# Weights of a hybrid trunk in transfers of four blocks, rows of 16 KB, from block 202 on

**Profiler page.** The page is one execution under the profiler, slowest core; times in us unless marked ns, Lnnn a source line. Parts: engine busy times, 40 slices in busy tenths (PEclk is TensorE's granted clock), DMA queues, the critical chain, the costliest instruction groups (busy, mean ns, idle before and its releaser), DMA issues.

```text
span 763.8 us, 8155 instructions; the slowest of 8 cores (760.9 to 763.8 us)
## 1 busy us (share of the span) xinstructions
PE 743.8 (97%) x3212; PEld 509.1 (67%) x3212; DVE 317.1 (42%) x430; ACT 257.1 (34%) x346; POOL 174.9 (23%) x84
## 2 busy tenths in 40 slices
PE   7999999999999999999999999999999999999986
PEld 6888788888888888888887445777644343653332
DVE  4676212443311334433567967888311211412101
ACT  5554222323221323243522993787300001321001
POOL 0055454454444444435323000000000100000000
PEclk9999999999999999999999999999999999999999
DMA  8994332322222221001395998999999999999993
GB/s 257 330 320 126 130 138 82 111 88 105 95 100 98 96 83 55 1 1 55 95 324 214 302 339 280 332 340 347 332 335 349 344 319 340 343 343 332 340 344 115
DMA packets 35797, 165.76 MB, mean 217 GB/s; under 512 B 4912, under 2 KB 5296, under 8 KB 25392
## 3 DMA queue, kind: packets, MB, share of 16 engines
q1 hardware_dynamic: 34512, 163.99, 63.8%
q10 hardware_dynamic: 1248, 1.25, 0.6%
HBM read 164.96 MB, written 0.26 MB: 216 GB/s over the span
## 4 chain that ended last, share of the span: by engine, by line
PE 89%; DMA 6%; DVE 3%; ACT 1%; issue 1%; SPq 0%; DVEq 0%; ACTq 0%
PE bank L1490 17%; PE bank L1491 16%; PE bank L1492 16%; PE bank L1575 9%; PE bank L1600 9%; PE bank L1587 5%; DMA raw_act<-weights_dram 4%; PE bank L1614 4%; PE bank L1650 4%; PE bank L1618 2%; DMA raw_early<-weights_dram 1%; DVE rounded_view L1243 1%; PE bank L1688 1%; PE bank L1690 1%; PE bank L1665 1%; PE bank L1538 1%
## 5 line engine op out<-in xcount | busy, mean ns | idle before, releaser
L1490 PE MATMUL bank<-hg_hi,w_hi 128*128 128x512 f32 x384 | 149.9, 390 | 0.0
L1492 PE MATMUL bank<-hg_hi,w_lo 128*128 128x512 f32 x384 | 149.4, 389 | 0.0
L1491 PE MATMUL bank<-hg_lo,w_hi 128*128 128x512 f32 x384 | 149.4, 389 | 0.0
L525 POOL TENSOR_TENSOR w_lo<-raw_early,w_hi 128x1024 fp32r<-128x1024 f32 x30 | 73.9, 2465 | 136.2 <-ACT w_hi L683 136.2
L525 POOL TENSOR_TENSOR w_lo<-raw_first,w_hi 128x1024 fp32r<-128x1024 f32 (+1 forms) x30 | 69.7, 2325 | 85.9 <-ACT w_hi L683 85.9
L1490 PEld LDWEIGHTS bank<-hg_hi,w_hi 128*128 128x128 f32 x384 | 72.1, 188 | 15.3 <-issue 0.2
L1491 PEld LDWEIGHTS bank<-hg_lo,w_hi 128*128 128x128 f32 x384 | 72.1, 188 | 15.2 <-issue 0.2
L1492 PEld LDWEIGHTS bank<-hg_hi,w_lo 128*128 128x128 f32 x384 | 72.1, 188 | 14.8
L1041 DVE TENSOR_TENSOR tmp<-bank,norms 128x512 f32<-128x512 f32 x44 | 30.0, 690 | 108.1 <-PE bank L1492 108.0
L1490 PE MATMUL bank<-act_hi,w_hi 128*128 128x512 f32 x176 | 68.6, 390 | 0.4 <-DVE act_lo L1110 0.4
L653 POOL TENSOR_TENSOR rs<-mean_sq,minus_half 128x1 f32<-128x1 f32 x6 | 4.7, 786 | 279.0 <-DVE mean_sq L1319 279.0
(11 more groups left out here) (260 smaller groups left out, 1031.7 us busy)
## 6 DMA issues: line engine op xcount, KB each, us to landing
raw_early<-weights_dram SPq DMA_DIRECT2D x63, 512.0 KB, 11.1
raw_hg<-weights_dram SPq DMA_DIRECT2D x20, 1024.0 KB, 14.3
raw_act<-weights_dram SPq DMA_DIRECT2D x20, 1024.0 KB, 12.7
raw_ring<-weights_dram SPq DMA_DIRECT2D x15, 1024.0 KB, 11.6
raw_first<-weights_dram SPq DMA_DIRECT2D x22, 512.0 KB, 3.3
raw_early<-weights_dram SPq DMA_DIRECT2D x10, 1024.0 KB, 13.8
raw_more<-weights_dram SPq DMA_DIRECT2D x17, 512.0 KB, 4.4
h<-weights_dram SPq DMA_DIRECT2D x8, 1024.0 KB, 13.6
```

The source lines that it names most:

```text
L525: unit.tensor_tensor(lo[:, cols], raw(b)[:, cols], hi[:, cols].bitcast(F32), ALU.subtract).then_inc(done, 1)
L1490: nc.tensor.matmul(dst, hi, x_hi[:, k, :], start=(k == 0), stop=False)
L1491: nc.tensor.matmul(dst, hi, x_lo[:, k, :], start=False, stop=False)
L1492: mm = nc.tensor.matmul(dst, lo, x_hi[:, k, :], start=False, stop=(k == k_tiles - 1))
```

**Starting point.**

| | before |
|---|---|
| median of 3 runs | 768.89 us |
| profiled execution, its own time | 765.94 us |
| its span, slowest core | 763.8 us (cores 760.9 to 763.8) |
| TensorE matmul busy | 743.8 us, 97% |
| VectorE, ScalarE, GpSimd busy | 317.1, 257.1, 174.9 us |
| moved by DMA | 165.76 MB, mean 217 GB/s |
| packets | 35797, under 8 KB 25392 |
| raw_hg, 20 transfers of 1024 KB, issue to landing | 14.3 us median |
| raw_ring, 15 transfers of 1024 KB | 11.6 us |
| h (the prefix places), 8 transfers of 1024 KB | 13.6 us |
| raw_early, 63 transfers of 512 KB | 11.1 us |

**Computes.**

```python
def swiglu(x, w_gu, w_down):
    g, u = jnp.split(x @ w_gu, 2, axis=-1)
    return (jax.nn.silu(g) * u) @ w_down

for layer in range(DEPTH):
    h = h + 0.5 * swiglu(rmsnorm(h, ffn_norm[layer, 0]), ffn_w_gu[layer, 0], ffn_w_down[layer, 0])
    hn = rmsnorm(h, mix_norm[layer])
    if layer < N_A_LAYERS:
        h = h + rg_lru_block(hn, lru_w_in[a], lru_conv_w[a], lru_conv_b[a], lru_gate_w[a],
                             lru_gate_b[a], lru_a_param[a], lru_w_out[a])
    else:
        h = h + swa_sink_attention(hn, k_band, v_band, valid, attn_w_q[b], attn_sinks[b],
                                   attn_w_o[b], pos)
    h = h + 0.5 * swiglu(rmsnorm(h, ffn_norm[layer, 1]), ffn_w_gu[layer, 1], ffn_w_down[layer, 1])
    if layer == N_A_LAYERS - 1:
        k_band, v_band, valid = shared_kv(h, kv_norm, w_kv, pos)
return rmsnorm(h, final_norm)
```

**Patch.** From block 202 on, four places that lie side by side are filled by one transfer of four blocks, if all four are free and were last taken at most FOUR_APART = 10 blocks apart. The four are the ring's slots 0 to 3 of one layer, four of hg, act or prefix, or the last four of early. Else the rule for pairs holds as before. The host writes such four blocks so that a partition's 16 KB lie together. The waits follow: one semaphore count for the transfer, and all its blocks wait for it.

```diff
-FIRST_PAIR = FFN[0]
-APART = 2
+FIRST_PAIR, FIRST_FOUR = FFN[0], FFN[1] + 40
+APART, FOUR_APART = 2, 10
...
+def four_of(place):
+
+    name, n = place
+    if name.startswith("slot"):
+        return [("slot" + str(slot), n) for slot in range(RING)]
+    first = n // 4 * 4 if name in ("hg", "act", "prefix") else RAW_EARLY - 4 if name == "early" else 0
+    return [(name, first + i) for i in range(4)] if first <= n and first + 4 <= len(RAW_PLACES[name]) else [place]
...
-        left = next((p for p in free if neighbours(p) == place), place)
-        right = neighbours(left)
-        if FIRST_PAIR <= b < N_BLOCKS - 3 and right in free and abs(freed[left] - freed[right]) <= APART:
-            places += [left, right]
-            seconds.append(b + 1)
-            freed[left], freed[right] = b, b + 1
-        else:
-            places.append(place)
-            freed[place] = b
-    return places, seconds
...
+        taken = [place]
+        for first, group, apart in ((FIRST_PAIR, pair_of(place), APART), (FIRST_FOUR, four_of(place), FOUR_APART)):
+            if (first <= b < N_BLOCKS - 1 - len(group) and len(group) > len(taken) and all(p in free for p in group)
+                    and max(freed[p] for p in group) - min(freed[p] for p in group) <= apart):
+                taken = group
+        groups[b] = len(taken)
+        for p in taken:
+            freed[p] = len(places)
+            places.append(p)
+    return places, groups
...
+LEADER = {b + n: b for b, size in GROUP.items() for n in range(size)}
...
-            def load_two(b):
-
-                wait_left_by_mixer(b)
-                wait_left_by_mixer(b + 1)
-                sp.dma_start(raw_two(b), weights[b:b + 2, :, :].rearrange("n p c -> (n p c)")
+            def load_group(b, size):
+
+                for n in range(size):
+                    wait_left_by_mixer(b + n)
+                sp.dma_start(raw_group(b, size), weights[b:b + size, :, :].rearrange("n p c -> (n p c)")
                              .rearrange("(p c) -> p c", p=P)).then_inc(raw_loaded[PLACE[b]], 16)
...
             def wait_loaded(b):
-                pe.wait_ge(raw_loaded[PLACE[b - (b in SECONDS)]], 16 * LOADS[b])
+                pe.wait_ge(raw_loaded[PLACE[LEADER[b]]], 16 * LOADS[b])
...
-    for b in SECONDS:
-        stream[b - 1:b + 1] = stream[b - 1:b + 1].transpose(1, 0, 2).reshape(2, P, BLK).copy()
+    for b, size in GROUP.items():
+        if size > 1:
+            stream[b:b + size] = stream[b:b + size].transpose(1, 0, 2).reshape(size, P, BLK).copy()
```

More of the change, by code:

```diff
@@ L140, with pair_of @@
 TAIL_TILE = FT - BLK // BAND
-FIRST_PAIR = FFN[0]
-APART = 2
-def neighbours(place):
+FIRST_PAIR, FIRST_FOUR = FFN[0], FFN[1] + 40
+APART, FOUR_APART = 2, 10
+def pair_of(place):
     name, n = place
     if name.startswith("slot"):
-        slot = int(name[-1])
-        return ("slot" + str(slot + 1), n) if slot % 2 == 0 else None
-    return (name, n + 1) if n % 2 == 0 and n + 1 < len(RAW_PLACES[name]) else None
+        slot = int(name[-1]) // 2 * 2
+        return [("slot" + str(slot), n), ("slot" + str(slot + 1), n)]
+    n = n // 2 * 2
+    return [(name, n), (name, n + 1)] if n + 1 < len(RAW_PLACES[name]) else [place]
+def four_of(place):
[4 more added lines that the diff above has]
+    return [(name, first + i) for i in range(4)] if first <= n and first + 4 <= len(RAW_PLACES[name]) else [place]
 def raw_places():
@@ L159, in raw_places @@
     freed = {place: before for place, (before, _) in windows.items()}
-    places, seconds = [], []
+    places, groups = [], {}
     while len(places) < N_BLOCKS:
@@ L164, in raw_places @@
         place = min(free, key=freed.get)
-        left = next((p for p in free if neighbours(p) == place), place)
-        right = neighbours(left)
-        if FIRST_PAIR <= b < N_BLOCKS - 3 and right in free and abs(freed[left] - freed[right]) <= APART:
-            places += [left, right]
-            seconds.append(b + 1)
-            freed[left], freed[right] = b, b + 1
-        else:
-            places.append(place)
-            freed[place] = b
-    return places, seconds
-PLACE, SECONDS = raw_places()
+        taken = [place]
[8 more added lines that the diff above has]
+    return places, groups
+PLACE, GROUP = raw_places()
+LEADER = {b + n: b for b, size in GROUP.items() for n in range(size)}
 LAST_IN_PLACE = [max((n for n in range(b) if PLACE[n] == PLACE[b]), default=None) for b in range(N_BLOCKS)]
-LOADS = [sum(PLACE[n] == PLACE[b - (b in SECONDS)] and n not in SECONDS for n in range(b + 1)) for b in range(N_BLOCKS)]
+LOADS = [sum(PLACE[n] == PLACE[LEADER[b]] for n in GROUP if n <= b) for b in range(N_BLOCKS)]
 def chunk_ends(f):
@@ L362, in raw, with raw_group @@
             return {"hg": raw_hg, "act": raw_act, "first": raw_first, "more": raw_more, "head": raw_head}[name][:, n, :]
-        def raw_two(b):
+        def raw_group(b, size):
             name, n = PLACE[b]
             if name == "prefix":
-                return h[:, 2 * n:2 * n + 4, :].rearrange("p a s -> p (a s)")
+                return h[:, 2 * n:2 * n + 2 * size, :].rearrange("p a s -> p (a s)")
             if name.startswith("slot"):
@@ L372, in raw_two @@
                   "head": raw_head}[name]
-            return of[:, n:n + 2, :].rearrange("p a s -> p (a s)")
+            return of[:, n:n + size, :].rearrange("p a s -> p (a s)")
         bank = [ctx.enter_context(nc.psum_tensor(f"bank{n}", [P, S], F32)) for n in range(8)]
@@ L634, in _ @@
             for b in range(2, N_BLOCKS):
-                if b + 1 in SECONDS:
-                    load_two(b)
-                elif b not in SECONDS:
+                if GROUP.get(b, 1) > 1:
+                    load_group(b, GROUP[b])
+                elif b in GROUP:
                     load(b)
@@ L847, in round_band_weights @@
                     act.wait_ge(lru_gated, 2 * n + 2)
-                act.wait_ge(raw_loaded[PLACE[b - (b in SECONDS)]], 16 * LOADS[b])
+                act.wait_ge(raw_loaded[PLACE[LEADER[b]]], 16 * LOADS[b])
                 nc.scalar.activation(band_head(b), raw(b), ACT.Copy).then_inc(band_w_rounded, 1)
```

**Forecast.** The prediction took the weight stream to bound the kernel where the change acts. It took a 3 us gain from 16 KB rows, capped at 5.6 us, and forecast 765.9 us, range 761.5 to 769.5, without writing out a sum.

**Effect.** The kernel needs nearly the same time, 0.48% more.

The changed kernel takes 771.12 us (median of 11 runs, 769.88 to 773.8); the kernel before takes 767.47 us (median of 11, 765.84 to 769.81). The ratio is 1.0048, 95% interval 1.0037 to 1.0058: slower by 3.7 us. The profiled execution took 769.88 us; its cores span 763.0 to 768.1 us. In some executions of the experiments some of the cores ran at a lower granted clock and the time was over 1.5% longer; the ratios leave those out.

The account below looks back on a forecast made before the run.

Parts of the forecast that it names:

- the weight stream bounds the kernel: Blocks 202 to 311, roughly 580 to 750 us: 57.7 MB of weights at 326 to 349 GB/s take about 171 us.
- rows of 16 KB give 3 us: For some 70% of these blocks, fewer descriptors raise the stream's rate; 3 us taken, between 1 to 2 and 6 us.
- a price of 20 ns for a row: In the weight stream, each row costs a fixed 20 ns or so, if 4 KB rows reach 330 and 8 KB rows 349 GB/s.
- the 6 us that it gives: Upper gain in the weight stream: mean rate going from 338 to about 350 GB/s with 16 KB rows.
- 70% were forecast: Share of blocks 202 to 311 to travel in 16 KB rows, as 32 of about 45 places can form fours.
- the forecast's 359 GB/s: Rate that 16 KB rows would reach in the weight stream if each row costs a fixed 20 ns or so.
- the coarser landings are covered: Where TensorE waits for fours: with 13 to 14 us from issue to landing, queued transfers cover a few blocks of about 1 us.
- 5.6 us of idle time are what can be won: TensorE's waits for these transfers, 4.1 + 1.5 us in all, cap the gain; beyond that TensorE sets the end.
- it would be slower if the queue ran dry waiting for places, at 772 us: In the band's down projection or attention, two 1.5 us gaps give about 772 us; slower by over 0.3% had chance 0.13.

**Why the prediction was wrong.**

Predicted were 765.9 us and a faster kernel; it became slower, 771.12 beside 767.47 us.

The main cause is one long wait of TensorE near the end and the low clock behind it. Blocks 301 to 308 now arrive in two transfers of four. TensorE, which there waits for every transfer, stands still for 3.5 to 4.5 us in one piece ahead of block 301; on seven of eight cores its granted clock falls from 1.00 to 0.50 (2.4 to 1.2 GHz); and it has eleven blocks left with hardly another wait, some 10.9 us at full clock (on core 7, 742.57 to 754.94 us less 1.52 us that the low clock took), so that nothing absorbs the loss. The matmuls of the last block end 2.7 us later in the mean of the cores, 2.0 of them by the low clock: two blocks behind the wait take 3.68 us in place of 1.94.

The runs bear it out. With these two transfers alone the kernel is slower by 0.43% (0.29 to 0.56), each run beside the kernel before on its own chip; with them alone put back to pairs the ratio is 0.9997 (0.9986 to 1.0008). With the transfers of before, and TensorE made to wait for four blocks there, it is slower by 0.36% (0.22 to 0.51). Eight matmuls without use in the wait bring the changed kernel to 1.0017 (1.0005 to 1.0029), so the clock makes some 0.3 of the 0.48%. The rest is the later start, and perhaps a share of the large transfer itself, which the runs do not separate.

Point by point:

- That the weight stream bounds the kernel: right up to about 740 us. With blocks 202 to 300 in rows of 4 KB in place of 8 KB the kernel is slower by 0.22%, as the stream is. But in the changed kernel the last eleven blocks are bound by TensorE.
- That rows of 16 KB give 3 us: this term was mis-sized. It rested on a price of 20 ns for a row, read from stretches at 330 and 349 GB/s as if the row's size made the difference; the 6 us that it gives were cut to 3 by judgement. The rows of 4 KB put the price at 5.6 to 10 ns, and the 2944 rows saved (19 fours took in 76 of the 110 blocks, 69% where 70% were forecast) at 1.0 to 1.9 us, an estimate; with seventeen of the fours and pairs at the end the kernel gained 0.14%, 1.1 us, at most. The traces show no gain beyond their scatter: from 560 to 744 us a core moved 62.4 MB before and 61.9 MB after (mean of eight cores), and on the chip where the kernel before takes 771.14 us 61.4 and 61.5 MB in two kernels with pairs there and 61.6 MB in two with fours. No core reached the forecast's 359 GB/s in a stretch of 20 us between 560 and 740 us; the highest in any of the kernels is 352. The Trainium skill (HBM Reference, Specifications (TRN2)) puts a core's share at about 358 GB/s when both cores of a pair stream, so it would have been at that share. Here, with eight cores streaming, their mean in stretches of 40 to 50 us is 328 to 343 GB/s, below it.
- That the coarser landings are covered, since 13 to 14 us lie between issue and landing (the medians for pairs in the page before are in fact 11.6 to 14.3 us): this is the step that failed. A deep queue covers the wait for a place. It does not help an engine that stands at the front of the stream: there a block in a four becomes usable when the fourth has landed, up to three blocks later, and at the rate of the stream a block takes 1.55 us (0.524 MB at 338 GB/s). The prediction named this change and priced it at nothing; it did not name the clock. What it costs is 3.3 us of the kernel's time (0.43%), the clock's part in it included.
- That 5.6 us of idle time are what can be won: that sum hid its pieces. From 700 us on they were no longer than 2.02 us on any core, and the clock stood at 1.00 through them. The change left the sum about the same on its slowest core (1.59 + 0.79 + 3.48 = 5.9 us) and put most of it into one piece. The Trainium skill (TensorE: Matmul & The Clock Gate, Part 1) says that the throttled state is the default and activity releases it; the trace agrees, 0.50 behind the long wait on seven of eight cores and 1.00 behind the short ones of the kernel before.
- That it would be slower if the queue ran dry waiting for places, at 772 us: close in time by chance, wrong in mechanism. Between 560 and 600 us the rate did fall, from 343 to 328 GB/s (mean of eight cores), and on the chip of the 771.14 us it was 330 and 333 GB/s in two kernels with these fours beside 335 and 338 in two without; but the kernel with these fours and pairs at the end has a ratio of 0.9997, so it cost nothing measurable. Whether waiting for four places is what lowers the rate there was not settled.

**What to carry to other kernels.**

Where an engine consumes a stream faster than it comes, as here, keep the last transfers small: what it loses is the time from the landing of the first piece it could use to the landing of the whole, and what it still has to do after that. Read idle time piece by piece and in order, not as a sum: in the kernel before, pieces of up to 2.02 us cost only themselves, while one of about 4 us also halved the clock for 3 to 9 us. Short pieces close together are not safe either (next section). And ask what follows: with the last eight blocks in pairs the clock fell on five cores a few blocks earlier, and the ratio was 0.9997, as TensorE had to wait again behind it. The Trainium skill (Perfetto Trace Analysis, DMA Optimizations) gives both sides, that larger transfers use the bandwidth better and that splitting lets some work start sooner; here, from 4 to 8 KB a row, the first was worth 0.2%, and at the last eight blocks the second was worth 0.4%.

**What the hardware showed that was not expected.**

- The clock can fall after shorter waits than 3.5 us. In the kernel with seventeen fours and pairs at the end, core 5 took 5.05 in place of 3.65 us for four blocks right behind a wait of 2.45 us, and in the changed kernel core 1 took 5.35 us behind a wait of 1.81 us, while core 2 took 3.65 us behind one of 1.94 us. With blocks 202 to 300 in single transfers, core 4 waited 0.87, 0.83 and 1.62 us with four matmuls between each two, and took 3.63 in place of 1.94 us for the next two blocks. And it need not fall after longer ones: core 0 of the changed kernel waited 3.99 us and took 1.94 us for the two blocks, and core 2 of the kernel with seventeen fours waited 2.98 us and took 3.65 us for four.
- The chip matters more than the change. The kernel before took 771.14 us on one chip and 766.75 on another. With its transfers, and TensorE made to wait for four blocks at the end, a core moved 337.5 GB/s from 560 to 600 us on the first and 342.5 on the second (mean of eight cores, one execution each).
- In one execution of the kernel before, with the DMA engines at a busy share of 1.00, the rate of two stretches of 20 us side by side is 326 and 349 GB/s. A busy share of 1.00 says that the engines have work, not at what rate it goes.
